# Two products for the pool halo, an earlier V split, and a narrower last key tile in an eight-core decoder kernel

## The edit

Four things:

- The halo part of the pool input gets its own tile, 128 rows per channel tile: rows 0 to 63 hold the high part of the first 64 tokens, rows 64 to 127 the low part. One product with the high weights and one with the low weights give the halo; `band_halo` is repeated at row 64 so that the window product adds both parts. The mean square of the halo is written to both halves.
- No group is multiplied ahead of the last eighth of the down projection; groups 0 and 1 come behind it, then the statistic, then 2 and 3. ScalarE copies group 0 before the root and the others behind it.
- VectorE splits the third V unit (`v, 1, 2`) ahead of the two subtractions of pair 2.
- Scores, logits and weighted values of the last key tile are computed for the 128 own queries; GpSimd zeroes that place of the three logit buffers once.

```diff
-POOL_EARLY = 1
+POOL_EARLY = 0
+ROOT_BEHIND = 1
...
+            gp.wait_ge(xg_lo, len(X_PIECES))
+            gp.wait_ge(sq_done, KD)
+            for buffer in logit:
+                gp.memset(buffer[1][:, (NT // 2 - 1) * Q2:NT // 2 * Q2], 0.0).then_inc(late_zeroed, 1)
...
             for j in range(KD):
...
-                act.activation(g_t[:, j * Q2:j * Q2 + QN], xr[:, xr_cols(j)], ACT.Copy,
-                               scale=gain_sb[:, 2 * KD + j:2 * KD + j + 1]).then_inc(g_hi, 1)
+                act.activation(g_t[:, j * 2 * OWN:j * 2 * OWN + OWN], xr[:, xr_cols(j, HALO)], ACT.Copy, scale=gain).then_inc(g_hi, 1)
+                act.activation(g_halo[:, j * P:j * P + HALF_ROWS], xr[:, j * QN:j * QN + HALF_ROWS], ACT.Copy, scale=gain).then_inc(g_hi, 1)
...
-            for g in range(POOL_EARLY, POOL_BEFORE_STAT):
+            for g in range(POOL_EARLY, ROOT_BEHIND):
                 z_part(g)
             root(1, 2, tok_stat, tok_stat[:, NT:2 * NT])
...
                     if p == V_BEHIND:
-                        split_until(U["v", 1, 1] + 1)
+                        split_until(U["v", 1, 2] + 1)
                     shifted(p, 0)
                     shifted(p, 1)
...
+            own_stat, halo_stat = (bank(b, 1) for b in DN0_STAT_BANKS)
+            mean_square(tok_stat[:, 0:1], (dn0_stat, 2), own_stat)
+            for first in (0, HALF_ROWS):
+                mm = mean_square(tok_stat[first:first + HALF_ROWS, 1:2], (dn0_stat, 2), halo_stat[0:HALF_ROWS])
+            mm.then_inc(ms_done, 1)
...
-                        mm = pe.matmul(score_psum(t, half), k_sb[r, t * P:(t + 1) * P], q_sb[p % 2][r, :], start=True, stop=True)
+                        c0 = first_query(t)
+                        mm = pe.matmul(score_psum(t, half)[:, c0:QN], k_sb[r, t * P:(t + 1) * P], q_sb[p % 2][r, c0:QN], start=True, stop=True)
...
-                for out_z, first, last in zip(z_psum(g), (HALO, 0), (QN, OWN)):
-                    for kt in range(2):
...
-                        pe.matmul(out_z, x_hi, hi[:, c], start=(kt == 0), stop=False)
-                        pe.matmul(out_z, x_lo, hi[:, c], start=False, stop=False)
-                        mm = pe.matmul(out_z, x_hi, lo[:, c], start=False, stop=(kt == 1))
...
+                for kt, c in enumerate(cols):
...
+                    pe.matmul(own_z, x_hi, hi[:, c], start=(kt == 0), stop=False)
+                    pe.matmul(own_z, x_lo, hi[:, c], start=False, stop=False)
+                    pe.matmul(own_z, x_hi, lo[:, c], start=False, stop=(kt == 1))
+                for kt, c in enumerate(cols):
+                    x_parts = g_halo[:, (2 * g + kt) * P:(2 * g + kt + 1) * P]
+                    pe.matmul(halo_z, x_parts, hi[:, c], start=(kt == 0), stop=False)
+                    mm = pe.matmul(halo_z, x_parts, lo[:, c], start=False, stop=(kt == 1))
...
-    band_halo[:HALO] = band[:HALO, :, :HALO_ROWS]
+    for part in range(2):
+        band_halo[part * HALF_ROWS:part * HALF_ROWS + HALO] = band[:HALO, :, :HALO_ROWS]
```

More of the change, by code:

```diff
@@ L44 @@
 HALO_ROWS = HALO + 1
+HALF_ROWS = P // 2
 OWN = T // CORES
@@ L213, in build @@
         h_t = at("mlp_in", [P, KD * QN], F32, HT)
-        g_t = at("pool_in_parts", [P, KD * Q2], F32R, OT)
+        g_t = at("pool_in_parts", [P, KD * 2 * OWN], F32R, OT)
+        g_halo = at("pool_in_halo_parts", [P, KD * P], F32R, LP + 18 * KB)
         hid = at("hidden", [P, NF * QN], F32, LP)
@@ L278, in build @@
         w_hi, w_lo, dn0_used, up1_used, dn1_used = (sem(n) for n in ("w_hi", "w_lo", "dn0_used", "up1_used", "dn1_used"))
-        consts_ready, e_zeroed, masked = sem("consts_ready"), sem("e_zeroed"), sem("masked")
+        consts_ready, e_zeroed, late_zeroed, masked = (sem(n) for n in ("consts_ready", "e_zeroed", "late_zeroed", "masked"))
         xg_hi, xg_lo, sq_done, sq_added = sem("xg_hi"), sem("xg_lo"), sem("sq_done"), sem("sq_added")
@@ L345, in pv_psum, with first_query @@
             return bank(PV_BANKS[p])[:, c:c + QN]
+        def first_query(t):
+            return HALO if t == NT - 1 else 0
         def score_psum(t, half):
@@ L650, in logits @@
                 act.wait_ge(s_full, TILE_GROUPS * p + t // TILES + 1)
+                if t == NT - 1 and p < len(logit):
+                    act.wait_ge(late_zeroed, p + 1)
+                c0 = first_query(t)
                 for half in range(2):
                     c = t % (NT // 2) * Q2 + half * QN
-                    act.activation(logit[p % 3][t // (NT // 2)][:, c:c + QN], score_psum(t, half), ACT.Identity,
+                    act.activation(logit[p % 3][t // (NT // 2)][:, c + c0:c + QN], score_psum(t, half)[:, c0:QN], ACT.Identity,
                                    bias=ncol[:, t * HEADS + 2 * p + half:t * HEADS + 2 * p + half + 1],
@@ L742, in _ @@
                 act.activation(sq_r[:, j * QN:(j + 1) * QN], xr[:, xr_cols(j)], ACT.Square).then_inc(sq2_done, 1)
-                act.activation(g_t[:, j * Q2:j * Q2 + QN], xr[:, xr_cols(j)], ACT.Copy,
-                               scale=gain_sb[:, 2 * KD + j:2 * KD + j + 1]).then_inc(g_hi, 1)
+                gain = gain_sb[:, 2 * KD + j:2 * KD + j + 1]
+                act.activation(g_t[:, j * 2 * OWN:j * 2 * OWN + OWN], xr[:, xr_cols(j, HALO)], ACT.Copy, scale=gain).then_inc(g_hi, 1)
+                act.activation(g_halo[:, j * P:j * P + HALF_ROWS], xr[:, j * QN:j * QN + HALF_ROWS], ACT.Copy, scale=gain).then_inc(g_hi, 1)
                 if j == POOL_AT:
@@ L748, in _ @@
                 split_until(LIMIT["dn0", j])
-            for g in range(POOL_EARLY, POOL_BEFORE_STAT):
+            for g in range(POOL_EARLY, ROOT_BEHIND):
                 z_part(g)
             root(1, 2, tok_stat, tok_stat[:, NT:2 * NT])
-            for g in range(POOL_BEFORE_STAT, len(WINDOWS)):
+            for g in range(ROOT_BEHIND, len(WINDOWS)):
                 z_part(g)
@@ L822, in split_until, with mean_square, rstd @@
                     dve.tensor_tensor(lo[:, :], raw[:, :], hi[:, :].bitcast(F32), ALU.subtract).then_inc(w_lo, 1)
-            def rstd(i, full, src, n, ms, rt, r0, nw, dst):
+            def mean_square(dst, full, src):
                 dve.wait_ge(*full)
-                dve.tensor_scalar(ms[:, 0:n], src, 1.0 / D, EPS, ALU.mult, ALU.add).then_inc(ms_done, 1)
+                return dve.tensor_scalar(dst, src, 1.0 / D, EPS, ALU.mult, ALU.add)
+            def rstd(i, n, ms, rt, r0, nw, dst):
                 dve.wait_ge(rt_done, i + 1)
@@ L877, in _ @@
             dve.tensor_reduce(tok_stat[:, 3 * NT:4 * NT], tiles3(sq_diag), mybir.AxisListType.X, ALU.add).then_inc(stat_full, 1)
-            rstd(0, (stat_full, 1), tok_stat[:, 3 * NT:4 * NT], NT, *(tok_stat[:, i * NT:(i + 1) * NT] for i in range(4)),
-                 rstd_col[:, :])
+            mean_square(tok_stat[:, 0:NT], (stat_full, 1), tok_stat[:, 3 * NT:4 * NT]).then_inc(ms_done, 1)
+            rstd(0, NT, *(tok_stat[:, i * NT:(i + 1) * NT] for i in range(4)), rstd_col[:, :])
             g3 = lambda a: a[:, :].rearrange("p (t h) -> p t h", h=HEADS)
@@ L1033, in _ @@
                 dve.tensor_tensor(x, down_sb[:, :], x, ALU.add).then_inc(x2_step, 1)
-                dve.wait_ge(g_hi, j + 1)
-                dve.scalar_tensor_tensor(g_t[:, j * Q2 + QN:(j + 1) * Q2], x, gain_sb[:, 2 * KD + j:2 * KD + j + 1],
-                                         g_t[:, j * Q2:j * Q2 + QN].bitcast(F32), ALU.mult, ALU.subtract).then_inc(g_lo, 1)
-                split_until(LIMIT["dn0", j])
-            rstd(1, (dn0_stat, 2), ps[:, :].rearrange("p (b n) -> p b n", n=HALF)[:, DN0_STAT_BANKS[0]:DN0_STAT_BANKS[1] + 1, 0], 2, *(tok_stat[:, i * NT:(i + 1) * NT] for i in range(4)), pool_rstd[:, :])
+                gain = gain_sb[:, 2 * KD + j:2 * KD + j + 1]
+                dve.wait_ge(g_hi, 2 * j + 1)
+                dve.scalar_tensor_tensor(g_t[:, j * 2 * OWN + OWN:(j + 1) * 2 * OWN], xr[:, xr_cols(j, HALO)], gain,
+                                         g_t[:, j * 2 * OWN:j * 2 * OWN + OWN].bitcast(F32), ALU.mult, ALU.subtract).then_inc(g_lo, 1)
+                dve.wait_ge(g_hi, 2 * j + 2)
+                dve.scalar_tensor_tensor(g_halo[:, j * P + HALF_ROWS:(j + 1) * P], xr[:, j * QN:j * QN + HALF_ROWS], gain,
+                                         g_halo[:, j * P:j * P + HALF_ROWS].bitcast(F32), ALU.mult, ALU.subtract).then_inc(g_lo, 1)
+                split_until(LIMIT["dn0", j])
+            own_stat, halo_stat = (bank(b, 1) for b in DN0_STAT_BANKS)
[3 more added lines that the diff above has]
+            mm.then_inc(ms_done, 1)
+            rstd(1, 2, *(tok_stat[:, i * NT:(i + 1) * NT] for i in range(4)), pool_rstd[:, :])
             dve.wait_ge(rstd_done, 2)
@@ L1252, in weighted_values @@
                         c, q = t * V_PITCH[g] + (p - V_FIRST[g]) * P + half * HD, t % (NT // 2) * Q2 + half * QN
-                        mm = pe.matmul(out_v[half * HD:(half + 1) * HD, :], v_sb[g][:, c:c + HD], logit[p % 3][t // (NT // 2)][:, q:q + QN],
```

(19 more changed lines are left out.)

## The program it belongs to

```
h = x
# layer 0: logit[t,s] = q_t.k_s/sqrt(64) + sum_{s<j<=t} log f_j, causal softmax, 16 heads
h = h + fox_attention(rmsnorm(h, g0)) ; h = h + relu(rmsnorm(h, g1) @ w1_0)**2 @ w2_0
# layer 1: per group g of 256 channels, window w in (2, 4, 8, 16)
d = mean of the last w tokens of rmsnorm(h, g2) - rmsnorm(h, g2)
h = h + (d @ w_pool[g]) * pool_scale ; h = h + relu(rmsnorm(h, g3) @ w1_1)**2 @ w2_1
out = rmsnorm(h, final_norm)
```

## Baseline

| what | value |
|---|---|
| median of 3 runs | 490.8 us |
| the profiled execution's own time | 490.64 us |
| its span in the profile | 488.8 us |
| TensorE matmul busy | 479.7 us (98%) |
| VectorE busy | 257.8 us (53%) |
| ScalarE busy | 238.3 us (49%) |
| GpSimd busy | 56.3 us (12%) |
| granted TensorE clock, by core | 0.996 to 0.999 |
| TensorE's share of the chain that ended last | 92% |
| 238 to 382 us (output projection, MLP 0): matmul busy | 144.00 of 144.00 us |
| 389 to 450 us (MLP 1): matmul busy, DMA share | 61.00 of 61.00 us, 0.99 |
| 86 to 106.4 us (before the V products): matmul busy | 19.63 of 20.40 us |

### One profiled run, no edit

One profiled execution on the slowest core, in us unless ns is written; L12 is line 12 of the kernel. 1 busy time (PEld: TensorE's weight loads), 2 busy tenths in 40 slices (PEclk: granted clock), 3 DMA queues, 4 the chain that ended last, 5 costly groups with the idle time before them and its releaser, 6 DMA issues.

```text
span 488.8 us, 7913 instructions; the slowest of 8 cores (488.5 to 488.8 us)
## 1 busy us (share of the span) xinstructions
PE 479.7 (98%) x3292; PEld 440.8 (90%) x3292; DVE 257.8 (53%) x347; ACT 238.3 (49%) x414; POOL 56.3 (12%) x47
## 2 busy tenths in 40 slices
PE   8999999999999999999999999999999999999994
PEld 6999888889998888899999999999999988888884
DVE  3865576890109758854111212111125688978896
ACT  5946577921256766553031111101025579977872
POOL 0034203121000211222000300000000040000000
PEclk9999999999999999999999999999999999999998
DMA  7924421110042114170799999998885699999921
GB/s 213 318 95 134 131 75 56 56 74 1 0 124 92 45 44 131 45 214 1 212 316 348 345 310 328 283 276 272 278 257 181 145 316 352 347 300 340 340 99 43
DMA packets 27683, 92.10 MB, mean 188 GB/s; under 512 B 3712, under 2 KB 5632, under 8 KB 27648
## 3 DMA queue, kind: packets, MB, share of 16 engines
q1 hardware_dynamic: 27360, 91.45, 59.2%
q10 hardware_dynamic: 288, 0.15, 0.1%
HBM read 91.06 MB, written 0.52 MB: 187 GB/s over the span
## 4 chain that ended last, share of the span: by engine, by line
PE 92%; DVE 3%; DMA 2%; ACT 2%; SPq 1%; issue 0%; DVEq 0%
PE acc L1425 13%; PE acc L1358 13%; PE acc L1192 5%; PE acc L1193 5%; PE acc L1194 5%; PE acc L1172 4%; PE acc L1174 4%; PE acc L1173 4%; PE acc L1232 3%; PE acc L1333 3%; PE acc L1449 3%; PE acc L1489 3%; PE acc L1487 3%; PE acc L1451 3%; PE acc L1488 3%; PE acc L1450 3%
## 5 line engine op out<-in xcount | busy, mean ns | idle before, releaser
L822 DVE TENSOR_TENSOR w_lob<-w_rawb,w_hib 128x1024 fp32r<-128x1024 f32 x66 | 77.2, 1231 | 4.9 <-ACT w_hib L569 4.9
L569 ACT ACTIVATE w_hib<-w_rawb 128x1024 fp32r<-128x1024 f32 x66 | 64.1, 1047 | 0.0
L1425 PE MATMUL acc<-hidden,w_rawb 128*128 128x143 f32 x512 | 63.3, 285 | 0.0
L1358 PE MATMUL acc<-mlp_in,w_rawb 128*128 128x143 f32 x512 | 63.0, 285 | 0.0
L1425 PEld LDWEIGHTS acc<-hidden,w_rawb 128*128 128x128 f32 x512 | 62.9, 190 | 0.0
L1358 PEld LDWEIGHTS acc<-mlp_in,w_rawb 128*128 128x128 f32 x512 | 62.8, 190 | 0.0
L653 ACT ACTIVATE logit<-acc,neg_decay_cols,key_scale 128x143 f32<-128x143 f32 x128 | 47.9, 506 | 11.8 <-PE acc L1232 11.8
L1172 PE MATMUL acc<-w_parts_a,x_gain_parts 128*128 128x384 f32 (+1 forms) x128 | 39.7, 310 | 0.8 <-DVE w_parts_a L822 0.8
L1173 PE MATMUL acc<-w_parts_a,x_gain_parts 128*128 128x384 f32 (+1 forms) x128 | 39.5, 309 | 0.0
L1174 PE MATMUL acc<-w_parts_a,x_gain_parts 128*128 128x384 f32 (+1 forms) x128 | 39.5, 309 | 0.0
L1020 DVE TENSOR_TENSOR hidden<-act_sb 128x286 f32<-128x286 f32 x16 | 9.0, 565 | 53.2 <-ACT act_sb L733 53.2
(11 more groups left out here) (197 smaller groups left out, 980.4 us busy)
## 6 DMA issues: line engine op xcount, KB each, us to landing
w_rawb<-in_weights SPq DMA_DIRECT2D x138, 512.0 KB, 10.5
w_rawa<-in_weights SPq DMA_DIRECT2D x19, 512.0 KB, 3.2
x_stage<-in_x_t SPq DMA_DIRECT2D x6, 512.0 KB, 10.1
w_vg_raw<-in_w_vg SPq DMA_DIRECT2D x8, 200.0 KB, 8.7
x_stage<-in_x_t SPq DMA_DIRECT2D x3, 256.0 KB, 5.9
residual<-in_x_own SPq DMA_DIRECT2D x1, 572.0 KB, 3.7
w_rawk<-in_weights SPq DMA_DIRECT2D x1, 512.0 KB, 14.2
w_rawq<-in_weights SPq DMA_DIRECT2D x1, 512.0 KB, 3.2
```

The source lines that it names most:

```text
L569: act.activation(hi[:, :], raw[:, :], ACT.Copy).then_inc(w_hi, 1)
L822: dve.tensor_tensor(lo[:, :], raw[:, :], hi[:, :].bitcast(F32), ALU.subtract).then_inc(w_lo, 1)
L1358: mm = pe.matmul(bank(2 * (i % 3) + half, QN), slot_of(u)[0][:, k * P:(k + 1) * P], h_t[:, k * QN:(k + 1) * QN], start=(k == 0), stop=(k = ...
L1425: mm = pe.matmul(bank(DN0_BANKS[j % 2], QN), slot_of(u)[0][:, kk * P:(kk + 1) * P], hid[:, k * QN:(k + 1) * QN], start=(k == 0), stop=(k = ...
```

## Timing with the edit

Run time went up by 1.2%.

The changed kernel takes 496.65 us (median), the kernel before 490.89 us beside it; the ratio is 1.0118, 95% interval [1.0107, 1.013]. It is slower by about 5.8 us, where 2.1 us faster were forecast.

The account below looks back on a forecast made before the run. TensorE was taken to set the pace where the change acts. Savings of 0.9, 0.85 and 0.4 us were summed to 2.15 us, taking 490.8 to 488.7 us, range 487.9 to 489.8.

Parts of the forecast that it names:

- The step that failed: On GpSimd before the all-reduce: the three memsets fall while it waits for the sum of squares; no time was charged.
- The pool stage: TensorE's group products: forty instead of forty-eight save 0.95 us, up to 0.15 us of wait may appear; net minus 0.9 us.
- The V split: Ahead of the V products: the third split, moved before two subtractions, ends TensorE's idle time there; minus 0.85 us.
- The last key tile: Scores and weighted values on 128 of 143 columns: 0.05 us saved a pair, 0.4 us over eight pairs.
- The way named for a slower end: Halo operations and memsets delay ScalarE and VectorE queues; up-projection splits come late, TensorE waits every unit; about 492.0 us, slower 0.04.

## Afterwards

### Why the prediction was wrong

The main cause: three memsets of 0.9 us in all on GpSimd, an engine that was idle, held back a load of GpSimd's code that used to hide, by 4.2 us past the time at which its result was needed; on TensorE this became 8 us. Added alone to the kernel before, they bring it to 498.8 us; moved to VectorE in the changed kernel, they leave it at 489.1 us, faster than the kernel before (490.8 to 491.0).

- **The step that failed**: "The three memsets fall while GpSimd waits for the sum of squares", and so cost nothing. The engine was idle, but its queue was not empty of work to come: the built program has a load of the all-reduce's code there, without a row in the profile, which could begin at 1.4 us and had 30 us of waiting to hide in. The memsets wait for the input until 29 us and stand ahead of it, so the all-reduce began at 35.75 us, 4.2 us behind the sum it needs. With a single column (0.10 us) in place of the three tiles the kernel before took 498.8 us too. With a small all-reduce at the start of the queue, and the memsets unmoved, the changed kernel took 488.6 us. The Trainium skill, "GPSIMD Engine Reference", section "Instruction dispatch", says that the first call to a freshly loaded kernel of that engine pays about 6 us (5.95 measured) "with no visible profile instruction". The trace agrees: 5.67 us between the last memset and the all-reduce, and no row for it.
- **How 4 us became 8.** The reciprocal root, which needs the all-reduce's sum, came 3.4 us later (rstd_col at 45.79 instead of 42.35 us). That alone costs about 1 us or less: with the late all-reduce left in, and GpSimd's multiplication of V held until VectorE's forget-gate chain had ended, the kernel took 489.5 us, against 488.6 and 489.1 with the all-reduce on time, and its first scores began 0.96 us later than in the kernel before. The rest is the meeting of that multiplication with VectorE. It has a load of its own ahead of it, which starts later as well and took longer: the multiplication began 7.7 to 12.3 us after the all-reduce's end, before 6.6 to 7.7. So it began at 49.6 to 54.2 us, before at 45.0 to 46.2. In the kernel before it met VectorE as well (two operations of the gate chain took 1.8 and 2.7 us instead of 0.29), but the chain still ended 0.37 us ahead of TensorE's need. Now the whole chain is later and the meeting lies nearer its end: on the slowest core two of its operations of 0.19 us took 2.6 and 2.7 us. TensorE stood idle for 4.6 us there, its granted clock fell to 0.50, and the first scores took 4.06 instead of 2.15 us. The Trainium skill, "SBUF — State Buffer", section "Who interferes with whom", says that a VectorE instruction with two SBUF inputs contends with a GpSimd instruction that reads SBUF, and calls the port pair that they share "an exclusive lock". The trace agrees: the stretched operations have two SBUF inputs and took 2.63 and 2.69 us, about the length of one of GpSimd's two multiplications (2.7 us). A VectorE operation with one of its two inputs in PSUM (the queries, core 3) kept its 0.29 us while the multiplication ran.
- **The slowest core decides.** Whether the two meet, and for how long, differs by core and execution. With the memsets alone six cores lost 0.4 to 1.1 us, since the multiplication began only behind the gate chain, and two, where it fell on the chain's end, 6 and 8; the kernel's time is that of the worst. In the changed kernel TensorE waited for the gate chain on every core, and spans ran from 491.4 to 494.7 us.
- **The pool stage**: forecast -0.9 us, measured -0.69. Forty products for forty-eight did save eight times 0.12 us, and the move behind the down products cost nothing on TensorE, as said. But the slack between the scaled band and the last group product went from 0.84 to 0.15 us, and the stretch of the window products took 0.23 us longer; the forecast allowed 0.15. It had the scaling end 2.5 us behind the statistic with 2.4 us of products to cover it; it ended 2.34 us behind it, with 2.49 us of products. What was left is too little to hide the weight load of the first window product, which began 0.28 us ahead of the last group product's end before and only 0.04 us ahead of it now; that this is the 0.23 us is argued from the trace, and no run tests it.
- **The V split**: forecast -0.85 us for the idle time ahead of the V products; that stretch is shorter by 0.96 us, which includes some of the next point, and the wait is gone.
- **The last key tile**: forecast -0.4 us over eight pairs; the stretch from the V products to the output projection is shorter by 0.36 us, a pair of scores 2.12 instead of 2.15 us, two weighted values 4.00 instead of 4.06.
- **The way named for a slower end**, late splits for the up projection (492.0 us), did not come: from there to the last sum it is 93.80 us against 93.78. The slower end came in a stretch for which no loss had been costed, because all three gains lay elsewhere.
- **The range** was made from the terms of the sum alone. It had no room for an operation whose cost was taken as nothing without a row that showed it.

Why the second load takes longer is argued only: before, the first 3.5 us of it had hardly any transfers beside them (DMA share 0.00 from 38 to 40 us, 0.04 from 40 to 42); after, it starts at 41.9 us, as the transfers do (DMA share 0.9 from 42 to 50 us). No run here separates that.

### What to carry to other kernels

Ahead of adding an instruction to an idle engine, list its queue as the program is built, with the instructions that have no row in the profile: an addition that waits late must not stand ahead of a load that hides early, and one cheap early use of the same operation is enough to bring that load forward. An operation moved by a few microseconds off the critical path may land on another that shares its way into SBUF with the engine on the path; where it isn't needed soon, make it wait for the critical chain, and check how much slack a meeting that costs nothing today has left. Where the slowest of eight cores decides, a collision that only some of them have is paid in full.

### What the runs showed that was not expected

- The all-reduce's first use costs 5.6 to 6.3 us behind a memset at 29 us, with little DMA traffic (share 0.14 from 30 to 32 us, 0.00 until 36); 7.7 us (8.6 on one core) at the start of the kernel, beside the input's transfers; and the gap ahead of the multiplication was between 6.6 and 15.4 us long where nothing else held the multiplication back. Every gap above 9 us had weight transfers beside it, but one of 7.0 us had them too (one column zeroed, core 1).
- A memset between two all-reduces calls for no new load: with a small all-reduce at the start, the three memsets stand between two all-reduces, and the second starts on time (32.08 us, the sum being ready).
- The 4.6 us without matmuls cost more than themselves: the granted clock was 0.50 from 60 to 66 us, 0.89 from 66 to 68 and 1.00 behind, and the stretch from the first to the third scores took 2.15 us longer on the slowest core.
